# Attention two units deep, a Fourier second stage folded by symmetry, and one pair of weight loads moved ahead of four conditioning chunks

### What does this kernel compute?

```python
def attention(q, k, v):            # per query block, 8 heads
    s = jnp.einsum("bqhd,bkhd->bhqk", qblk, k).astype(jnp.float32) * scale
    p = jax.nn.softmax(s, axis=-1)
    return jnp.einsum("bhqk,bkhv->bqhv", p.astype(v.dtype), v)

def fourier_mix(u):                # 4 groups of 128 channels
    ug = u.astype(jnp.float32).reshape(B, N, FOURIER_GROUPS, FOURIER_GROUP_CH)
    f = jnp.fft.fft2(ug, axes=(1, 3), norm="ortho").real
    return f.reshape(B, N, FOURIER_WIDTH).astype(u.dtype)
...
    gates = jax.nn.sigmoid(proj[..., FOUR_END:] + prm["b_gate"])
    g_a, g_c, g_f = jnp.split(gates, N_BRANCHES, axis=-1)
    return (g_a * y_attn + g_c * y_conv + g_f * y_four) @ prm["w_out"]
...
        ada_x = jax.nn.silu(c) @ w_ada[l] + b_ada[l]   # conditioning, per layer
```

### Which lines change?

Attention: the step list puts the transposition of a unit two units behind its scores instead of one, and the product one step later; a third probability buffer lies over cT. All transposed probabilities are copied by ScalarE (before, one tile of two by VectorE). The score scale is folded into the copy of q, so that the maximum comes out negated from one instruction, and one reciprocal serves both tiles.

Fourier: ScalarE stores tokens 129 to 255 of a stream in reverse. The channel stage adds a token and its mirror token by one chain of two matmuls, the second with cosine columns and negated sine columns that GpSimd makes. The token stage then has two matmuls per group and stream instead of four. Token 128 is put right on VectorE: one small matmul ("middle") gives its column, which is added to the odd outputs.

Loads: the last branch and gate loads of the gating go ahead of the chunks of steps 16 to 19, instead of behind those of step 17.

```diff
-    for u in range(len(units) + 2):
+    for u in range(len(units) + 3):
...
-        if u >= 3 and u % 2:
-            steps.append(("O", u - 2))
-        if 1 <= u <= len(units):
-            steps.append(("PT", u - 1))
+        if u >= 4 and u % 2 == 0:
+            steps.append(("O", u - 3))
+        if 2 <= u < len(units) + 2:
+            steps.append(("PT", u - 2))
...
-        probs = probs_b[:, :].rearrange("p (b t k) -> p b t k", b=2, t=2)
+        probs = [w.rearrange("p (t k) -> p t k", t=2) for w in (probs_b[:, 0:1024], probs_b[:, 1024:2048],
+                                                                cT[:, 0:2, :].rearrange("p a b -> p (a b)"))]
...
             for n in range(2, 20):
+                if n == 16:
+                    branch_item(2, 1)
+                    gate_item(2, 1)
                 for c, half in chunks_at(n) if l == 0 else []:
                     chunk_item(("3", "3b")[half], 1, c, half)
-                if n % 4 == 1 and n < 18:
+                if n % 4 == 1 and n < 16:
                     b, j = divmod((n - 5) // 4, 2)
                     branch_item(b + 1, j)
                     gate_item(b + 1, j)
...
+                    if name == "f":
+                        wait_full(act_e, l, name, f)
+                        of_streams = lambda a: a[:, 0:n_tok].rearrange("p (s n) -> p s n", n=SEQ)
+                        into, full = of_streams(fT[:, f, :]), of_streams(bank(l, name, f))
+                        nc.scalar.activation(into[:, :, 0:P + 1], full[:, :, 0:P + 1], ACT.Copy)
+                        nc.scalar.activation(into[:, :, P + 1:SEQ], full[:, :, SEQ - 1:P:-1], ACT.Copy).then_inc(emptied["act"], 1)
...
-                        wait_full(act_e, l, "PT", h, s, 1)
-                        nc.scalar.activation(probsT[:, u % 2, 0:nk, P:2 * P],
-                                             bank(l, "PT", h, s, 1)[:, 0:P * nk].rearrange("p (k q) -> p k q", q=P),
-                                             ACT.Copy).then_inc(emptied["act"], 1)
+                        for t in range(2):
+                            wait_full(act_e, l, "PT", h, s, t)
+                            nc.scalar.activation(probsT[:, u % 2, 0:nk, P * t:P * t + P],
+                                                 bank(l, "PT", h, s, t)[:, 0:P * nk].rearrange("p (k q) -> p k q", q=P),
+                                                 ACT.Copy).then_inc(emptied["act"], 1)
...
                     for s in range(act // 2):
-                        dst = group(l, "four1", f, s)
-                        for t in range(2):
-                            ins = nc.tensor.matmul(dst[:, 256 * t:256 * t + 256], fT[:, f, tile(2 * s + t)], dft_c,
-                                                   start=True, stop=True)
-                        ins.then_inc(psum_full, 1)
-                        sum_chunks("four1", f, s)
+                        ins = chain(dst[:, SEQ * s:SEQ * s + SEQ],
+                                    [(fT[:, f, tile(2 * s)], dft_c), (fT[:, f, tile(2 * s + 1)], dft_mirrored)])
+                    ins.then_inc(psum_full, 1)
+                dst = group(l, "middle")
+                nc.tensor.matmul(dst[:, 0:FG * act // 2], dft_c[:, 0:FC], fT[:, :, P:n_tok:SEQ], start=True, stop=True).then_inc(psum_full, 1)
...
-                                    [(ab[:, t, a, :], dft_n[:, a, t, :]) for t in range(2) for a in range(2)])
+                        ins = chain(dst[:, SEQ * s:SEQ * s + SEQ], [(ab[:, s, a, :], dft_n[a]) for a in range(2)])
...
-                        V.tensor_copy(qtok[:, t, 4 * j:4 * j + 4, :], bank(l, "qup", t, j)[:, 0:4 * QK].rearrange("p (h d) -> p h d", h=4))\
-                            .then_inc(emptied["dve"], 1)
+                        V.tensor_scalar(qtok[:, t, 4 * j:4 * j + 4, :], bank(l, "qup", t, j)[:, 0:4 * QK].rearrange("p (h d) -> p h d", h=4),
+                                        ATT_SCALE, None, ALU.mult).then_inc(emptied["dve"], 1)
...
+                wait_full(dve, l, "middle")
+                V.tensor_scalar(middle[:, 0:FG * S], bank(l, "middle")[:, 0:FG * S], -2.0 / SEQ ** 0.5, None, ALU.mult).then_inc(emptied["dve"], 1)
+                wait_emptied(dve, l, "middle")
                 for f in range(FG):
                     if l == 0 and f % 2 == 0:
                         add_piece(0, 9, f // 2)
                     wait_full(dve, l, "four2", f)
-                    V.tensor_copy(fT[:, f, 0:n_tok], bank(l, "four2", f)[:, 0:n_tok]).then_inc(emptied["dve"], 1)
...
+                    V.tensor_copy(into[:, :, 0:SEQ:2], full[:, :, 0:SEQ:2])
+                    V.tensor_tensor(into[:, :, 1:SEQ:2], full[:, :, 1:SEQ:2],
+                                    middle[:, S * f:S * f + S].rearrange("p (s a) -> p s a", a=1).to_broadcast([P, S, P]), ALU.add)\
...
-                    for t in range(2):
-                        c = 2 * (u % 2) + t
-                        wait_emptied(dve, l, "S", h, s, t)
-                        link(V.reciprocal(sinv[:, c:c + 1], ssum[:, c:c + 1]))
+                    c0 = 2 * (u % 2)
+                    wait_emptied(dve, l, "S", h, s, 1)
+                    link(V.reciprocal(sinv[:, c0:c0 + 2], ssum[:, c0:c0 + 2]))
...
-                        if u >= 1:
-                            normalise(u - 1)
                         for t in range(2):
                             c = 2 * (u % 2) + t
                             wait_full(dve, l, "S", h, s, t)
-                            link(V.reduce_max(smax[:, c:c + 1], bank(l, "S", h, s, t)[:, 0:keys], AX))
-                            V.tensor_scalar(nmax[:, c:c + 1], smax[:, c:c + 1], -ATT_SCALE, None, ALU.mult).then_inc(max_ready[l], 1)
+                            V.tensor_reduce(nmax[:, c:c + 1], bank(l, "S", h, s, t)[:, 0:keys], AX, ALU.max, negate=True)\
+                                .then_inc(max_ready[l], 1)
+                        if u >= 1:
+                            normalise(u - 1)
                     elif kind == "PT":
-                        if u == len(units) - 1:
-                            normalise(u)
-                        nk = 4 if s == 0 else 2
-                        wait_full(dve, l, "PT", h, s, 0)
-                        V.tensor_copy(probsT[:, u % 2, 0:nk, 0:P],
-                                      bank(l, "PT", h, s, 0)[:, 0:P * nk].rearrange("p (k q) -> p k q", q=P)).then_inc(emptied["dve"], 1)
+                        if u == len(units) - 2:
+                            normalise(u + 1)
```

More of the change, by code:

```diff
@@ L158, in plan @@
         for f in range(FG):
-            for s in range(act // 2):
-                add("act", "four1", f, s)
+            add("act", "four1", f)
+        g.add("dve", l, "middle")
         for f in range(FG):
@@ L172, in plan @@
                 for t in range(2):
-                    g.add("act" if kind == "S" else alternate(t), l, kind, h, s, t)
+                    g.add("act", l, kind, h, s, t)
         for b in range(3):
@@ L317, in hybrid_layers @@
         dft_c = head[:, 0:256]
-        dft_n = head[:, 256:1280].rearrange("p (a c n) -> p a c n", a=2, c=2)
+        dft_n = [head[:, 256:512], head[:, 768:1024]]
+        dft_mirrored = head[:, 512:768]
+        middle = head[:, 1024:1024 + 2 * FG]
         ropek = head[:, 1280:1408].rearrange("p (t d) -> p t d", t=NTILE)
@@ L426, in hybrid_layers @@
         params_loaded = by_layer("params_loaded")
-        dft_loaded = one("dft_loaded")
+        dft_loaded, mirrored_ready = one("dft_loaded"), one("mirrored_ready")
         cond_loaded = one("cond_loaded")
@@ L879, in _ @@
                     pool.wait_ge(x_updated[l - 1], 2 * ACTIVE[l - 1])
-                pool.dma_start(head[:, 0:1280], C["dft"]).then_inc(dft_loaded, 16)
+                for c0, c1 in ((0, 512), (768, 1024)):
+                    pool.dma_start(head[:, c0:c1], C["dft"][:, c0:c1]).then_inc(dft_loaded, 16)
+                pool.wait_ge(dft_loaded, 32 * (l + 1))
+                nc.gpsimd.tensor_copy(dft_mirrored[:, 0:FC], dft_c[:, 0:FC]).then_inc(mirrored_ready, 1)
+                nc.gpsimd.tensor_scalar(dft_mirrored[:, FC:2 * FC], dft_c[:, FC:2 * FC], -1.0, None, ALU.mult).then_inc(mirrored_ready, 1)
                 def load_cols(lc):
@@ L1127, in _ @@
                         root(4, 8 + act)
-                    if name != "u":
+                    if name in "bc":
                         wait_full(act_e, l, name, f)
-                        nc.scalar.activation({"b": bT, "c": cT, "f": fT}[name][:, f, 0:n_tok], bank(l, name, f)[:, 0:n_tok], ACT.Copy)\
+                        nc.scalar.activation({"b": bT, "c": cT}[name][:, f, 0:n_tok], bank(l, name, f)[:, 0:n_tok], ACT.Copy)\
                             .then_inc(emptied["act"], 1)
+                    if name == "f":
[4 more added lines that the diff above has]
+                        nc.scalar.activation(into[:, :, P + 1:SEQ], full[:, :, SEQ - 1:P:-1], ACT.Copy).then_inc(emptied["act"], 1)
                     split_in(i + 2)
@@ L1146, in _ @@
```

(57 more changed lines are left out.)

### What did one profiled run look like?

One profiled execution on the slowest core, in us unless ns is written; L12 is line 12 of the kernel. 1 busy time (PEld: TensorE's weight loads), 2 busy tenths in 40 slices (PEclk: granted clock), 3 DMA queues, 4 the chain that ended last, 5 costly groups with the idle time before them and its releaser, 6 DMA issues.

```text
span 1549.4 us, 22791 instructions
## 1 busy us (share of the span) xinstructions
PE 1469.1 (95%) x7755; PEld 1041.5 (67%) x7755; DVE 940.6 (61%) x1630; ACT 611.0 (39%) x1041; POOL 293.5 (19%) x376
## 2 busy tenths in 40 slices
PE   5999999899989999999999998999899899999996
PEld 2688575688867856767777755966799775555553
DVE  1777889788986576777777756547656641222222
ACT  2432235423323435555566534433554521111212
POOL 4000000001112003556655520000001021111110
PEclk9999999999999999999999999999999999999999
DMA  9943440266576165999999966515256369999994
GB/s 334 331 166 113 136 163 1 83 218 212 196 266 245 40 269 187 340 358 369 369 368 374 365 239 212 190 49 227 82 193 215 143 243 371 373 414 414 414 416 172
DMA packets 122232, 382.36 MB, mean 247 GB/s; under 512 B 18818, under 2 KB 23490, under 8 KB 103472
## 3 DMA queue, kind: packets, MB, share of 16 engines
q1 hardware_dynamic: 106624, 352.25, 60.4%
q0 software_dynamic: 14176, 25.94, 4.8%
q10 hardware_dynamic: 1360, 3.23, 0.5%
HBM read 382.05 MB, written 21.06 MB: 260 GB/s over the span
## 4 chain that ended last, share of the span: by engine, by line
PE 76%; DVE 9%; DMA 8%; issue 2%; ACT 2%; SPq 1%; POOL 0%; POOLq 0%; ACTq 0%; DVEq 0%
PE ps L1813 7%; PE ps L1843 6%; PE ps L1414 6%; PE ps L1642 4%; PE ps L1644 4%; PE ps L1643 4%; PE ps L1846 4%; PE ps L1787 3%; PE ps L1789 3%; PE ps L1788 3%; DMA ring<-in_w_up_e 3%; PE ps L1776 3%; PE ps L1538 2%; PE ps L1539 2%; PE ps L1540 2%
## 5 line engine op out<-in xcount | busy, mean ns | idle before, releaser
L2486 DVE TENSOR_TENSOR ring_lo<-ring,m_lo 128x1024 fp32r<-128x1024 f32 x128 | 156.0, 1222 | 13.6 <-ACT m_lo L1282 4.2
L1282 ACT ACTIVATE m_lo<-ring 128x1024 fp32r<-128x1024 f32 x128 | 135.6, 1061 | 45.2 <-PE ps L1789 32.0
L1642 PE MATMUL ps<-ring_lo,w_hi 128*128 128x512 f32 (+1 forms) x384 | 130.6, 340 | 4.7 <-DVE ring_lo L2273 4.5
L2053 DVE SCALAR_TENSOR_TENSOR Grow<-ring,small,Grow 128x512 f32<-128x512 f32 x182 | 131.1, 749 | 3.8
L1643 PE MATMUL ps<-h_lo,w_hi 128*128 128x512 f32 (+1 forms) x384 | 129.6, 337 | 0.0
L1813 PE MATMUL ps<-ring,oT_b 128*64 128x256 f32 x1088 | 124.9, 382 | 1.5 <-DMA ring<-in_w_up_e 1.5
L2511 DVE COPY head<-ps 128x128 f32<-128x128 f32 (+1 forms) x67 | 23.7, 354 | 164.3 <-PE ps L1825 164.3
L918 POOL TENSOR_TENSOR qkv<-qkv,head 128x512 f32<-128x512 f32 (+1 forms) x32 | 37.0, 1156 | 387.1 <-DVE head L2319 387.1
L1813 PEld LDWEIGHTS ps<-ring,oT_b 128*64 128x64 f32 x1088 | 75.2, 137 | 42.4 <-issue 6.5
L1787 PE MATMUL ps<-m_lo,oT_lo 128*128 128x512 f32 x256 | 103.3, 403 | 0.0
L1788 PE MATMUL ps<-ring_lo,oT_lo 128*128 128x512 f32 x256 | 100.6, 393 | 0.0
(11 more groups left out here) (361 smaller groups left out, 3336.6 us busy)
## 6 DMA issues: line engine op xcount, KB each, us to landing
ring<-in_w_gate_e SPq DMA_DIRECT2D x67, 1024.0 KB, 9.3
ring<-in_w_up_e SPq DMA_DIRECT2D x66, 1024.0 KB, 13.0
ring<-in_w_ada SPq DMA_DIRECT2D x36, 1024.0 KB, 5.6
qkv<-in_w_down_e SPq DMA_DIRECT2D x34, 1024.0 KB, 9.4
ring<-in_w_in SPq DMA_DIRECT2D x13, 2048.0 KB, 11.0
cT<-in_w_down_e SPq DMA_DIRECT2D x16, 1024.0 KB, 9.2
fT<-in_w_down_e SPq DMA_DIRECT2D x16, 1024.0 KB, 9.4
qkv<-in_w_in SPq DMA_DIRECT2D x7, 2048.0 KB, 10.1
```

The lines of the kernel that those rows point to most:

```text
L1282: nc.scalar.activation(pair(e_hi, j), pair(gu[u], j), ACT.Copy).then_inc(e_hi_ready, 1)
L1642: nc.tensor.matmul(dst[:, 0:n_tok], hi, h_hi_of[l][:, k, 0:n_tok], start=k == 0, stop=False)
L2053: ins = V.scalar_tensor_tensor(into, w[:, k, :], by, into, ALU.mult, ALU.add)
L2486: V.tensor_tensor(pair(gu_lo[u], j), pair(gu[u], j), pair(e_hi, j).bitcast(f32), ALU.subtract).then_inc(e_lo_ready, 1)
```

### What were the times without the change?

| what | value |
|---|---|
| time, median of 3 runs | 1545.99 us (1545.63 to 1548.02) |
| profiled execution, span | 1549.4 us |
| TensorE (PE) busy | 1469.1 us (95%) |
| VectorE (DVE) busy | 940.6 us (61%) |
| ScalarE (ACT) busy | 611.0 us (39%) |
| chain that ended last | PE 76%, DVE 9%, DMA 8% |
| layer 0: end of Fourier, attention | about 197 to 283 us |
| layer 0: gating | from 283 us |
| layer 1: end of Fourier, attention | about 1050 to 1102 us |

### What was expected?

VectorE was taken to bound layer 0's attention, TensorE the Fourier stage in layer 1, a late gate load the first gating. 5.5 + 1.5 + 3.2 + 6 = 16.2 us, less about 1.5, gives 14.7: 1531 us, range 1524 to 1538.

### Faster or slower?

The kernel now needs 0.66% less time.

| | before | after |
|---|---|---|
| time, median of 4 runs each | 1547.01 us | 1537.02 us |
| ratio | | 0.9934, 95% interval 0.9920 to 0.9949 |
| profiled execution, span | 1549.4 us | 1535.5 us |
| TensorE / VectorE / ScalarE busy | 1469.1 / 940.6 / 611.0 us | 1455.4 / 921.9 / 618.3 us |

A forecast was written before the change was run, and what follows sets the result against it.

The forecast's parts named there:

- slow start of attention: Layer 0's attention starts slower after TensorE's idling, taking about 1.5 us off the gain.
- Gating, 6 us predicted: First gating: last gate load issued about 18 us earlier lands ahead of use, delayed chunks arrive in time; 6 us gained.
- Layer 1's Fourier stage, 3.2 us predicted: Layer 1's second Fourier stage, 6.92 us of TensorE on the path, halves its matmuls; 3.2 us gained.
- Layer 0's Fourier stage, nothing predicted: Layer 0's conditioning pieces start behind the middle column's wait, TensorE merely idles some 7 us longer; nothing gained.
- Layer 0's attention, 5.5 us predicted: Copies and small multiplies leave VectorE, ScalarE has room, TensorE bounds the stretch; at most 8 us, 5.5 counted.
- Layer 1's attention, 1.5 us predicted: Layer 1's attention is nearer TensorE's limit, so the same attention change gains 1.5 us.
- The strongest way to a slower kernel: ScalarE paces both attentions and late conditioning chunks stall VectorE's weight splits: 1550 us; chance of slower 0.02.

The follow-up runs named there:

- fold alone: The kernel before with only the folded Fourier stage of the change: 1546.96 us, ratio 1.0013.
- sums moved: The changed kernel with the sums of conditioning chunks 8 and 9 moved to the gating's first step: 1536.57 us, ratio 0.9930 to the kernel before.

### Why was the prediction right in its direction and too high in its gain?

The forecast was 14.7 us less: 6 from the gating, 3.2 from layer 1's Fourier stage, 5.5 and 1.5 from the attention of layers 0 and 1, less 1.5 for a slow start of attention. Measured were about 10.

The main cause of the gain is two savings on TensorE's path, by stages about 8.5 of the 10 us: the earlier load of the last gate weights (gating 212.05 to 206.71 us, 5.3 us; moved alone, the loads gave a ratio of 0.9971, some 4.5 us) and the halved second Fourier stage of layer 1 (3.2 us in every trace that has it). The change that looked largest, the deeper attention, was to bring 7 us and brought 0.4 in layer 0 and 0.1 in layer 1. That the time still fell into the range, 1 us inside its slow end (1537.02 against 1538), is owed to the range's width and to the other two terms; there was luck in it.

The stages add up to 5.3 + 3.2 + 0.6 + 0.4 + 0.1 = 9.6 us. The three parts measured each alone do not show the same: loads 0.9971, fold 1.0013 (no gain, though its layer 1 stage is 3.2 us shorter), attention 0.9985, together some 5 us, which their intervals leave open by about 4 either way. That the parts simply add is not shown.

- **Gating, 6 us predicted: right.** The step was that the load comes about 18 us earlier, lands ahead of its use, and that the chunks behind it do not stall VectorE. It is issued at 420.7 in place of 438.25; TensorE is busy 14.00 of the 14 us in which it had been busy 11.83; and the matmuls at 0.54 of full clock, from 454.0 to 460.8 before, behind 4.22 us of idling, are gone. Idling and the low clock behind it went together: 5.3 us.
- **Layer 1's Fourier stage, 3.2 us predicted: right.** 93.03 us to 89.80 from the first projection to the first scores, and 89.77 to 89.81 in the four other traces with the fold.
- **Layer 0's Fourier stage, nothing predicted: right for its own stretch (0.6 us gained), but its price was mis-sized.** The step was that TensorE would merely idle some 7 us longer, at a price of 1.5 us behind it. TensorE idled 6.7 us while VectorE added conditioning pieces, and the first scores then took 3.78 us, not the 1.97 that they take at full clock. With attention's change alone the stretch lasted 61.31 us, with the fold beside it 64.00: 2.7 us, of which 2.2 lie before the first product (15.3 us after the first scores, against 13.1), the rest at the end, where the clock fell once more.
- **Layer 0's attention, 5.5 us predicted: the term that failed.** That VectorE would leave the path and TensorE set the pace is what the chain shows: a pair of heads takes 12.9 us in place of 14.3 (247.50 to 261.81 us in the trace before). Two things were left out or taken too low. First, the prediction took ScalarE to have room for all copies without asking what else stands in its order: four copies of conditioning sums, which TensorE has just added up, and two DMA issues hold ScalarE from 238.57 to 241.96, the copies of probabilities wait behind them, and TensorE waits for those. At full clock the stretch lasts 61.31 us with the sums there and 58.69 with them moved into the gating, 2.6 us less. Second, with units two deep more work stands ahead of the first product: it comes 13.1 us after the first scores at full clock, before 11.7. So attention's change alone, at full clock and with the sums in place, gained 64.36 - 61.31 = 3.05 us; behind the fold's low clock it lost 2.7 of them, and 0.4 was left. The 5.7 us between 64.36 and 58.69 look like the prediction's 5.5, but are not attention's alone: the sums held up the old order as well (timeline of the kernel before).

```profile
231.63 1.95 PE L1625 MATMUL ps<-probsT_b,qkv 128*64 128x256 f32 x16 [0.22 <-ACT probsT_b L1175]
...
239.14 0.16 DVE L2237 RECIPROCAL small<-small 128x1 f32<-128x1 f32 x1 [0.94 <-ACT probs_b L1169]
...
247.50 1.95 PE L1625 MATMUL ps<-probsT_b,qkv 128*64 128x256 f32 x16 [0.23 <-ACT probsT_b L1175]
```

VectorE idles 0.94 us behind ScalarE's copies of sums (234.61 to 237.00), and the pair of heads with the sums takes 15.87 us, the next 14.31: up to 1.6 us. No run has the old attention with the sums moved out.
- **Layer 1's attention, 1.5 us predicted: wrong.** The two profiled executions show 41.87 and 40.32 us, which looks like a hit, but the old attention took 40.45 us in the trace with the loads alone and in that with the fold alone. The profiled execution of before has 3.4 us of low clock there that the others lack. The new attention takes 40.31 to 40.32: 0.1 us. TensorE already stood in the chain of the old order for half of the stretch, and going two deep mostly moved its work ahead: the first product comes 15.4 us after the first scores, before 13.2, and what lies behind it is 2.3 us shorter. Old order (loads alone), then the new (attention alone), each first scores, first product and first gate matmul, from the chains:

```profile
1058.17 1.14 PE ps L1613 x2
...
1071.37 1.88 PE ps L1628 x16
...
1098.66 0.36 PE ps L1645
```

```profile
1056.20 2.00 PE ps L1613 x4
...
1071.58 1.88 PE ps L1628 x16
...
1096.54 0.35 PE ps L1645
```

- **The rest.** The experts of layer 0 took 2.3 us less in the profiled pair. Over all eight traces that stage runs from 413.6 us (fold alone) to 421.2 us (sums moved) though none of these kernels changes it, so this is scatter. Layer 1's gating took 104.7 us in five traces and 106.1 to 106.2 in the three that have 3.4 us of low clock in it, before among them. With these and layer 1's attention (1.55 us) the profiled pair shows 13.9 us where the timed runs show 10.

The strongest way to a slower kernel that was named, ScalarE as the pace of both attentions and late conditioning chunks that stall the weight splits, for 1550 us, did not come about: from the first to the third pair of heads the chain of layer 0's attention leaves TensorE only at the sums and at the copies waiting behind them, between 238.57 and 244.70 us; and TensorE was busy all of the 38 us of the gating, 424 to 462, in which most of the delayed chunks come in.

That the fold brings the low clock to the first scores is shown: all three traces with the folded stage as it stands (the change, the fold alone, the change with the sums moved) begin layer 0's attention at the low level of 1.2 GHz, and all three with the old stage (the kernel before, the loads alone, attention alone) at 2.4 GHz. The Trainium skill, page "TensorE: Matmul & The Clock Gate", section "HAM oscillation — how this bites in real kernels", says that TensorE is throttled again when it idles between groups of matmuls; the trace agrees, with 6.7 us of idling and 3.78 us in place of 1.97. What stays open is how surely filling the gap prevents it. When three quarters of layer 0's folded matmuls were issued twice, so that TensorE idled 1.5 us at most ahead of the first scores, the clock was full up to these in both traces, yet in one of the two it fell 2 us behind them, for 6.8 us, and the first product came 15.4 us after the first scores, in the other 13.2; the two programs are the same up to the first product. The same page, section "What's actually happening", says that the number of matmuls at the low clock varies from run to run of one kernel; the traces agree in this pair and in that of the change with and without the sums moved, the same up to the first product too, with 10.2 and 17.1 us of low clock there. The timed runs with the doubled matmuls alone (ratio 0.9920, 0.9893 to 0.9948) do not tell that kernel from the change (0.9934), though their granted clock was higher, 0.987 to 0.993 against 0.985 to 0.986.

### What carries over to other kernels?

When copies are moved to an engine that has room by its busy time, read its instruction order in that stretch: one unrelated group of 3.4 us stood ahead of the moved copies and cost 2.6 us, where it had cost up to 1.6 before. A deeper order also puts more work ahead of the first result; here that took 1.5 us in layer 0 and 2.2 in layer 1, where it ate nearly all of the gain. When matmuls are cut out ahead of a stretch that another engine releases, the freed time is idling, and the clock's fall behind it can cost more than was saved there (2.7 us against 0.6 here). And a gain that two profiled executions show in a stage should be held against other traces with that stage unchanged, before it is credited to the change.

### What did the runs show of the hardware?

- Issuing three quarters of layer 0's folded Fourier matmuls twice, the second pass over the first, cost nothing that can be measured (ratio to the kernel before 0.9920, against 0.9934 without): TensorE's busy time in the 23.3 us ahead of the first scores rose from 16.61 to 21.86 us, all of it out of idling.
- With the same program up to the first product of layer 0's attention, one execution granted full clock and another fell to 1.2 GHz for 6.8 us, though no idling of TensorE ahead of it lasted longer than 1.5 us. Two other programs, the same up to that product, with 6.7 us of idling, had 10.2 and 17.1 us of low clock.
- At the end of layer 0's attention, where TensorE waits for the last copies (up to 2.3 us at a time), the clock falls in six of the eight traces: the first gate matmuls then take 0.43 us each for about seven of them (the change) or longer (loads alone, 10.2 us of low clock), against 0.23 us.
